# Three of six expert tiles change their gather order: u and v rows of prompt tiles 1 and 2 fetched together, no mixed rows, first outputs turned through one bank in halves

## The chip, the cores and the metric

The kernel runs on one core of one Trainium2 chip. The metric is the device time of one execution in microseconds (us), and the profile is one execution of the same program with the hardware profiler on. Engines are named as in the profile: PE (matrix products), PEld (its weight loads), DVE (elementwise work, reductions, the row dot products), ACT (activations, copies out of PSUM), POOL (issues the indirect gathers and does little else here), SP (issues the plain loads of weights).

## The reference

Two layers are applied to 256 prompt tokens and 128 sample tokens (8 streams of 16). Each layer is a mixer (pooling, a gated MLP over chunks, differential attention) and then PEER, a layer of 16384 experts per layer of which each token uses 128. The part that matters here is PEER:

```python
q = (hf @ w_pq).reshape(n, PEER_HEADS, 2, PEER_HALF)
s = jnp.einsum('nhjd,hjkd->nhjk', q, sub_keys)
sv, si = lax.top_k(s, PEER_TOPK)
...
tv, ti = lax.top_k(cand, PEER_TOPK)
eidx = jnp.take_along_axis(cidx, ti, axis=-1)        # 128 experts of each token
gate = jax.nn.softmax(tv, axis=-1)
...
a = jnp.einsum('tkd,td->tk', u_tab[eidx], hx)        # one dot product a fetched u row
w = gate * jax.nn.gelu(a, approximate=False)
out = jnp.einsum('tk,tkd->td', w, v_tab[eidx])       # weighted sum of the v rows
x = x + gt2 * out
```

A row of u or of v is 1024 float32 numbers, 4 KB.

## The kernel before

**Tiles and units.** The 384 tokens of a layer are three tiles of 128 tokens, one a partition: tile 0 is the sample, 1 and 2 the prompt; tiles 3, 4, 5 are the same in layer 1. A *front* is everything of a layer but the experts: `front(0)` sample and `front(1)` prompt in layer 0, `front(2)` and `front(3)` the same in layer 1. `front(2)` needs the finished output of tile 0, `front(3)` those of tiles 1 and 2.

**Rows.** One gather instruction on POOL fetches one row for each of the 128 tokens. The table `uv` holds u and v of an expert side by side. A `u` or `v` entry takes 4 KB a partition (L479, L484), an `f` entry the 8 KB pair (L475). All land in one ring of 18 slots of 4 KB (`ring`; an `f` entry takes two slots, `pair`). POOL waits before each issue until the old holder of the slot is used up.

**Two ways of a tile.** A *turned* tile has 128 `u` entries (DVE forms a dot product with each, L847), then one GELU for all, a transposition of the 128x128 weights into `Wd`, and 128 `v` entries, which PE sums in batches of four (L1333): for `v` PE needs neither DVE nor ACT. A *fused* tile has 128 `f` entries, each worked off alone: DVE dot product of the u half (L847), ACT GELU of that one column (L556), DVE writes a diagonal matrix of weights into one of three buffers (L857), PE multiplies it with the v half and adds up in two PSUM banks (L1318). Before, tiles 4 and 5 are fused, the other four turned.

**The order of work.** `ORDER` lists the 1280 entries (512 `u`, 512 `v`, 256 `f`); its index p is called the position. Every engine walks through it in `gathers(to)`, and the steps of a front are put between by hand: `tick(n, k)` runs an engine's gathers up to position `tick_at(n, k)` and then the front's step k follows, on each engine at the same position. `SPAN[n]` is the stretch of positions over which the steps of `front(n)` are spread by their `COST`. Instructions of an engine run in the order written. In a fused stretch DVE does at position p the dot product of p and then the diagonal of p-1, and PE multiplies p-1 there:

```python
if p < END and ORDER[p][0] in "uf":      # DVE
    dot(p)
if p and ORDER[p - 1][0] == "f":
    diagonal(ORDER[p - 1][1])
...
if p and ORDER[p - 1][0] == "f":         # PE
    weigh_one(p - 1)
```

A step `T_PQ + u` (one of 16 a front) is on PE the product with a weight chunk (L1544) and `scores(u - 1)` (L1533), on ACT the copies of both out of PSUM, and on DVE `topk(u - 1)`, five operations that wait for the copied scores (L1065 to L1072). A step `T_OUT + c` (one of 8) is on PE the product L1516 and on DVE two operations with its result (L1053, L1054). The squares and norms before them (`norm`) go PE, ACT, DVE, PE in the same way (L915 to L920).

**Before** the positions run: `u` of tile 0 and `v` of tile 0; the last 24 `v` alternate with the first 24 `u` of tile 1; `u` of tile 1; 112 `u` of tile 2 alternate with 112 `v` of tile 1; `v` of tile 2, whose last 24 alternate with 24 `u` of tile 3; the rest of `u`, then `v` of tile 3; `f` of tile 4, `f` of tile 5. `front(1)` has positions 0 to 209, `front(2)` 385 to 728 (beside the alternating rows and `v` of tile 2), `front(3)` 795 to 1000 (beside tile 3). The choice of the experts of tile t+1 is spread over what is left before it (`experts`).

**Outputs.** After a tile ACT copies the sum from PSUM (`outputs`), PE transposes it in eight pieces (`turn_outputs`) and DVE adds it to x (`y_residual`); for tiles 0 to 3 sum and transposition use the same banks 2 and 3.

Of the kernel before, what the change touches and what calls it, by code (L numbers as in the profile page):

```python
# [18 lines left out]
KD = D // P  # L19
# [64 lines left out]
NBATCH = P // 4  # L84
LAG = 16
HEAD = 104

# [4 lines left out]

def mixed(x, y):
    return [e for pair in zip(x, y) for e in pair]


FUSED = (4, 5)
TURNED = tuple(t for t in range(TILES) if t not in FUSED)
# [4 lines left out]
ORDER = []  # L103
for _l in range(DEPTH):
    _t = 3 * _l
    if _l:
        ORDER += rows("u", _t, P - HEAD, P) + rows("v", _t, 0, P) + rows("f", _t + 1, 0, P) + rows("f", _t + 2, 0, P)
        continue

    ORDER += rows("u", _t, 0, P) + rows("v", _t, 0, HEAD) + mixed(rows("v", _t, HEAD, P), rows("u", _t + 1, 0, P - HEAD))  # L110
    ORDER += rows("u", _t + 1, P - HEAD, P) + rows("u", _t + 2, 0, LAG) + mixed(rows("u", _t + 2, LAG, P), rows("v", _t + 1, 0, P - LAG))
    ORDER += rows("v", _t + 1, P - LAG, P)
    ORDER += rows("v", _t + 2, 0, HEAD) + mixed(rows("v", _t + 2, HEAD, P), rows("u", _t + 3, 0, P - HEAD))
END = len(ORDER)
# [5 lines left out]
OUT_AT = {AT["f" if t in FUSED else "v", t * P + P - 1] + 1: t for t in range(TILES)}  # L120
RES_AT = {p + (3 if t < TILES - 1 else 0): t for p, t in OUT_AT.items()}
RES_OF = {t: p for p, t in RES_AT.items()}
Y_BANK = (2, 2, 2, 2, 4, 2)
YT_BANK = (2, 2, 2, 2, 6, 6)
Y_FREE = (None, None, None, None, None, 3)

# [19 lines left out]
LEAD = 24  # L146
SPAN = ((0, 0), (0, FIRST_OF[T0[1]] - LEAD), (AT["u", 2 * P] + 1, AT["v", 2 * P] + HEAD - 16), (RES_OF[2] + 1, FIRST_OF[T0[3]] - LEAD))

# [32 lines left out]
def build(nc, a, o):  # L181

    ctx = ExitStack()
    with ctx:
# [135 lines left out]
        f_gelu, f_diag, f_pe = sem("f_gelu"), sem("f_diag"), sem("f_pe")  # L320
        v_pe, y_ev, y_pe, y_add = sem("v_pe"), sem("y_ev"), sem("y_pe"), sem("y_add")

# [164 lines left out]
        def _(act):  # L487
# [5 lines left out]
            def rsqrt(dst, src, size, taken):  # L493

                step(act.activation(dst, src, ACT.Ln, bias=cst[:, C_EPS:C_EPS + 1], scale=1.0 / size), taken)  # L495
                return act.activation(dst, dst, ACT.Exp, scale=-0.5)

            act.wait_ge(ld_first, 16 * 4)
            act.activation(cT[:], cT[:], ACT.Silu).then_inc(silu_done, 1)
            act.preload_act_table_set(LOG_EXP)  # L500
            act.wait_ge(line_pe, 1)
# [44 lines left out]
            def gelu(t):  # L546
                act.wait_ge(u_dot, (t + 1) * P)
                act.activation(adot[t % 3][:], adot[t % 3][:], ACT.Gelu).then_inc(gelu_done, 1)
                if t < T0[UNITS - 1]:
                    act.preload_act_table_set(LOG_EXP)  # L550

            def gelu_one(m):

                act.wait_ge(u_dot, m + 1)
                one = adot[m // P % 3][:, m % P:m % P + 1]
                act.activation(one, one, ACT.Gelu).then_inc(f_gelu, 1)  # L556

            def diagonals(t):
# [34 lines left out]
            def front(n):  # L593
# [16 lines left out]
                for u in range(ZN):  # L610
# [41 lines left out]
                    if u == 2 and g == 0:  # L652
                        act.wait_ge(lamdot, l + 1)
                        act.activation(lam[:, 0:2], lam[:, 0:2], ACT.Exp).then_inc(lamexp, 1)
                    if u == 14:
# [102 lines left out]
            def softmax(n, t, part):  # L758

                act.wait_ge(tvs_done, EP0[t] + part + 1)  # L760
                v = tvs[n == 0][:, part * PH // PARTS_OF[t]:(part + 1) * PH // PARTS_OF[t], :]
                act.activation(v, v, ACT.Exp).then_inc(texp_done, 1)

# [14 lines left out]
        def _(dve):  # L778
# [40 lines left out]
            def gathers(to):  # L819
                for p in range(at_[0], to):  # L820
# [6 lines left out]
                    if p in RES_AT:  # L827
                        y_residual(RES_AT[p])
                at_[0] = max(at_[0], to)
# [33 lines left out]

            def y_residual(t):

                dve.wait_ge(y_pe, t + 1)
                m = mods[t // 3]
                row = 5 * KD
                x = xg[int(t % 3 > 0)]
                if t % 3:  # L870
                    cols = slice((t % 3 - 1) * P, (t % 3) * P)
                    for k in range(KD):
                        src = ps[:, YT_BANK[t] + k // 4, k % 4 * P:(k % 4 + 1) * P]
                        ins = stt(x[:, k, cols], src, m[:, row + k, 0:1], x[:, k, cols], ALU.mult, ALU.add)
                    step(ins, y_add)
                    return
                y = ysb[0].rearrange("p (k b s) -> p k b s", k=KD, b=NB)
                src = ps[:, 2:4, :].rearrange("p v (k b s) -> p (v k) b s", k=4, b=NB)
                step(tt(y, src, m[:, row:row + KD, 1:C9].unsqueeze(3).broadcast_to([P, KD, NB, NS]), ALU.mult), chain)
                step(tt(x[:].rearrange("p k n -> p (k n)"), x[:].rearrange("p k n -> p (k n)"), ysb[0], ALU.add), y_add)  # L880

# [314 lines left out]
        def _(pe):  # L1196
# [54 lines left out]
            def gathers(to):  # L1251
                for p in range(at_[0], to):
                    if TOK_AT.get(p, 0) in FUSED:
                        tokens(TOK_AT[p])
                    if p and ORDER[p - 1][0] == "f":
                        weigh_one(p - 1)
                    if p in OUT_AT:
                        turn_outputs(OUT_AT[p])
                    if p in WT_AT:
                        turn_weights(WT_AT[p])  # L1260
                    if TOK_AT.get(p, 0) and TOK_AT[p] not in FUSED:
                        tokens(TOK_AT[p])
                    if p < END and ORDER[p][0] == "v" and ORDER[p][1] % 4 == 3:
                        batch(ORDER[p][1] // 4)
# [43 lines left out]
            def weigh_one(p):  # L1308
# [3 lines left out]
                f = FI[t] * P + i  # L1312
                if i == 0 and Y_FREE[t] is not None:
                    pe.wait_ge(y_add, Y_FREE[t] + 1)
# [21 lines left out]

            def turn_outputs(t):

                pe.wait_ge(y_ev, t + 1)
                for k in range(KD):  # L1340
                    ins = nc.tensor.transpose(ps[:, YT_BANK[t] + k // 4, k % 4 * P:(k % 4 + 1) * P], ysb[int(t % 3 > 0)][:, k * P:(k + 1) * P], idn)
                ins.then_inc(y_pe, 1)
# [332 lines left out]
```

## Time and profile before

| what | us |
|---|---|
| median of 3 runs (2439.34 to 2439.66) | 2439.59 |
| the profiled execution, its own time | 2438.66 |
| its span, first to last instruction | 2436.8 |
| busy: PE 1570.5, DVE 1450.4, POOL 1253.8, ACT 264.1 | |
| mean granted TensorE clock (1 is 2.4 GHz, 0.5 is 1.2 GHz) | 0.831 |
| read from HBM: 962.38 MB, 397 GB/s over the span | |

A busy share is the time in which an engine has an instruction running. The DMA share is the mean busy share of the 16 DMA engines, and GB/s what they moved. POOL's busy time is the issuing of gathers; the bytes move after that, in the DMA engines.

### The profile page before, as it was taken

How to read it: one execution, taken by the hardware profiler on the slowest of the kernel's cores; microseconds unless marked ns; L12 is line 12 of the kernel's file. 1: busy time of each engine (PE TensorE's matmuls, PEld its weight loads, DVE VectorE, ACT ScalarE, POOL GpSimd, SP SyncE). 2: the span in 40 equal slices, each digit the busy share in tenths (PEclk: the TensorE clock that was granted, in tenths of full speed). 3: DMA queues.
4: the chain of work that ended last, by engine and by line, in shares of the span. 5: the costliest groups of instructions: out<-in, count | busy, mean ns of one | idle time of the engine just before them, and what ended most of it. 6: DMA issues, size and time to landing. Idle time of an engine off the chain costs nothing.

```text
span 2436.8 us, 22449 instructions
## 1 busy us (share of the span) xinstructions
PE 1570.5 (64%) x7578; PEld 845.9 (35%) x7578; DVE 1450.4 (60%) x3496; ACT 264.1 (11%) x815; POOL 1253.8 (51%) x1345
## 2 busy tenths in 40 slices
PE   4888676695300166455665377399677777777776
PEld 2656564452000143123331056266222223322222
DVE  1225999736499945545351488915556668655655
ACT  1111211210000010100100021211000001000000
POOL 2111556666777666566567675645743333333331
PEclk8979887897655587577778688699789998999999
DMA  9998999999999999999999999999999999999997
GB/s 377 374 379 292 354 409 397 409 409 409 409 409 409 369 395 408 409 409 410 409 409 409 409 409 409 400 348 409 376 419 420 420 420 398 420 419 420 420 420 308
DMA packets 223145, 969.17 MB, mean 398 GB/s; under 512 B 25684, under 2 KB 26708, under 8 KB 183864
## 3 DMA queue, kind: packets, MB, share of 16 engines
q0 software_dynamic: 191104, 850.51, 87.0%
q1 hardware_dynamic: 31920, 117.22, 12.5%
q8 instruction: 62, 1.02, 0.2%
q14 instruction: 51, 0.42, 0.0%
q10 hardware_dynamic: 8, 0.01, 0.0%
HBM read 962.38 MB, written 5.27 MB: 397 GB/s over the span
## 4 chain that ended last, share of the span: by engine, by line
PE 33%; DMA 30%; DVE 22%; POOL 7%; issue 6%; ACT 1%; SPq 1%; DVEq 0%; POOLq 0%; ACTq 0%
DMA ring<-in_uv,eV 13%; PE ps L1318 13%; DVE ring L847 12%; DMA pair<-in_uv,eU 8%; PE ps L1333 6%; PE ps L1544 6%; POOL ring L484 5%; DMA ring<-in_uv,eU 5%; DMA wring<-in_win 2%; DVE dg L857 2%; PE ps L1516 2%; POOL ring L479 1%; PE ps L1376 1%; DMA wring<-in_wpq 1%; PE ps L1217 1%
## 5 line engine op out<-in xcount | busy, mean ns | idle before, releaser
L847 DVE CUSTOM_DVE_ANT_0 ring<-ring,ps 128x1024 f32<-128x1024 f32 x512 | 600.9, 1218 | 289.5 <-DMA ring<-in_uv,eU 196.5
L484 POOL DMA_INDIRECT ring<-in_uv,eV x512 | 490.3, 958 | 320.5 <-PE ps L1333 179.3
L479 POOL DMA_INDIRECT ring<-in_uv,eU x512 | 488.1, 953 | 251.0 <-DVE adot L847 115.2
L1318 PE MATMUL ps<-pair,dg 128*128 128x512 f32 x1024 | 497.7, 614 | 142.5 <-DVE dg L857 142.2
L1333 PE MATMUL ps<-ring,Wd 128*32 128x512 f32 x2048 | 341.5, 802 | 333.0 <-DMA ring<-in_uv,eV 328.6
L847 DVE CUSTOM_DVE_ANT_0 pair<-pair,ps 128x1024 f32<-128x1024 f32 x256 | 312.3, 1220 | 258.7 <-DMA pair<-in_uv,eU 223.9
L475 POOL DMA_INDIRECT pair<-in_uv,eU x256 | 242.7, 948 | 396.5 <-PE ps L1318 384.2
L1318 PEld LDWEIGHTS ps<-pair,dg 128*128 128x128 f32 x1024 | 178.2, 191 | 460.1 <-issue 459.6
L1333 PEld LDWEIGHTS ps<-ring,Wd 128*32 128x32 f32 x2048 | 72.2, 132 | 531.8 <-issue 527.8
L1544 PE MATMUL ps<-h,wring 128*128 128x128 f32 (+1 forms) x1024 | 196.3, 349 | 22.6 <-ACT h L589 16.0
L1544 PEld LDWEIGHTS ps<-h,wring 128*128 128x128 f32 x1024 | 165.6, 204 | 81.9 <-issue 59.8
L1376 PE MATMUL ps<-h,wring 128*128 128x128 f32 (+1 forms) x768 | 143.4, 348 | 30.0 <-DMA wring<-in_win 11.3
L1376 PEld LDWEIGHTS ps<-h,wring 128*128 128x128 f32 x768 | 126.7, 206 | 53.6 <-issue 34.1
L1065 DVE MAX8 sv<-sc 128x8 f32<-128x128 f32 x160 | 40.6, 287 | 174.0 <-ACT sc L491 172.2
L556 ACT ACTIVATE adot<-adot 128x1 f32<-128x1 f32 x256 | 51.8, 203 | 630.6 <-DVE adot L847 630.6
L457 POOL DMA_DIRECT2D wada<-in_wada x42 | 22.5, 536 | 184.0 <-PE ps L1217 184.0
L1516 PE MATMUL ps<-h,wring 128*128 128x128 f32 (+1 forms) x512 | 97.1, 347 | 16.5 <-ACT rs L495 10.8
L1516 PEld LDWEIGHTS ps<-h,wring 128*128 128x128 f32 x512 | 81.5, 200 | 46.0 <-issue 14.3
L857 DVE TENSOR_SCALAR dg<-cst,adot,gate 128x128 f32<-128x128 f32 x256 | 88.3, 345 | 4.2 <-ACT adot L556 2.2
L1296 PE MATMUL ps<-cst,eF 128*128 128x128 f32 x4 | 1.8, 438 | 126.4 <-DVE eU L1180 126.4
L1380 PEld LDWEIGHTS ps<-wring,h 128*128 128x128 f32 x576 | 68.0, 197 | 9.3 <-issue 8.2
L1380 PE MATMUL ps<-wring,h 128*128 128x128 f32 x576 | 69.2, 281 | 0.7 <-ACT vtok L491 0.7
(214 smaller groups left out, 1177.2 us busy)
## 6 DMA issues: line engine op xcount, KB each, us to landing
wada<-in_wada POOLq DMA_DIRECT2D x42, 1024.0 KB, 10.1
wring<-in_win SPq DMA_DIRECT2D x72, 512.0 KB, 7.0
wring<-in_wpq SPq DMA_DIRECT2D x64, 576.0 KB, 7.6
wring<-in_wout SPq DMA_DIRECT2D x32, 512.0 KB, 6.9
ring<-in_uv,eU POOLq DMA_INDIRECT x512, 13.2
ring<-in_uv,eV POOLq DMA_INDIRECT x512, 13.3
wada<-in_wada SPq DMA_DIRECT2D x6, 1024.0 KB, 13.8
wring<-in_ckT SPq DMA_DIRECT2D x8, 512.0 KB, 6.8
```

Of the source, the lines that this page charges most:

```text
L475: g.indirect_dma_start(pair[SLOT[p] // 2][:], None, a["uv"], bass.IndirectOffsetOnAxis(ap=eU[t % 3][:, i:i + 1], axis=0)).then_inc(ld_r[SL ...
L479: g.indirect_dma_start(ring[SLOT[p]][:], None, one_row, bass.IndirectOffsetOnAxis(ap=eU[t % 3][:, i:i + 1], axis=0)).then_inc(ld_r[SLOT[p] ...
L484: g.indirect_dma_start(ring[SLOT[p]][:], None, one_row, bass.IndirectOffsetOnAxis(ap=eV[t % 3][:, tok:tok + 1], axis=0)).then_inc(ld_r[SLO ...
L556: act.activation(one, one, ACT.Gelu).then_inc(f_gelu, 1)
L847: nc.vector.tensor_tensor_reduce(row, row, ps[:, 0:2, :].rearrange("p b d -> p (b d)"), 1.0, 0.0, ALU.mult, ALU.add, adot[t % 3][:, k:k + ...
L857: ts(dg[f % NDG][:], cst[:, C_ID:C_ID + P], adot[t % 3][:, i:i + 1], gate[t % 3][:, i:i + 1], ALU.mult, ALU.mult).then_inc(f_diag, 1)
L1318: ins = mm(ps[:, Y_BANK[t] + half, :], dg[f % NDG][:], pair[SLOT[p] // 2][:, D + half * 512:D + (half + 1) * 512], start=(i == 0), stop=(i ...
L1333: ins = mm(ps[QUAD * q:QUAD * q + QUAD, 2 + half, :], Wd[:, QUAD * q + c, :], ring[SLOT[at4[q]]][:, half * 512:(half + 1) * 512], start=(c ...
L1376: ins = mm(ps[:, 4 + u % 2, 0:N], weight("z", u, k), h[:, k, :], start=(k == 0), stop=(k == KD - 1))
L1380: ins = mm(ps[:, 4 + u % 2, i * P:(i + 1) * P], h[:, k, i * P:(i + 1) * P], weight("z", u, k), start=(k == 0), stop=(k == KD - 1))
L1516: ins = mm(ps[:, 4 + c % 2, 0:N], weight("out", c, k), h[:, k, :], start=(k == 0), stop=(k == KD - 1))
L1544: ins = mm(ps[:, 4 + u % 2, 0:N], weight("pq", u, k), h[:, k, :], start=(k == 0), stop=(k == KD - 1))
```

## The change

Tiles 1 and 2 become fused like 4 and 5, so that only the two sample tiles 0 and 3 stay turned. The alternating rows are gone: the positions are now `u`, `v` of tile 0, `f` of tile 1, `f` of tile 2, `u`, `v` of tile 3, `f` of tiles 4 and 5, in all 1024 entries of which 512 are `f`. `front(1)` gets positions 0 to 232, `front(2)` 368 to 496 (the last 16 rows of tile 1 and the first 112 of tile 2), `front(3)` 516 to 744. The outputs of tiles 0 and 1 are transposed in two halves through bank 7, since tiles 1 and 2 start at once to add up in banks 2 and 3; the second half waits for DVE to have read the first. ACT notes which table it holds, and where GELUs of single columns may have come between, it loads the table for Ln and Exp again before a front uses it. The instructions of the fronts are otherwise the same.

```diff
--- before.py
+++ after.py
@@ -82,35 +82,21 @@
 NFULL = 4 * 16
 NCAND = NFULL + 12 * 4
 NBATCH = P // 4
-LAG = 16
-HEAD = 104
 
 
 def rows(kind, t, a, b):
     return [(kind, t * P + i) for i in range(a, b)]
 
 
-def mixed(x, y):
-    return [e for pair in zip(x, y) for e in pair]
-
-
-FUSED = (4, 5)
+FUSED = (1, 2, 4, 5)
 TURNED = tuple(t for t in range(TILES) if t not in FUSED)
 TI = {t: i for i, t in enumerate(TURNED)}
 FI = {t: i for i, t in enumerate(FUSED)}
 NDG = 3
 
 ORDER = []
-for _l in range(DEPTH):
-    _t = 3 * _l
-    if _l:
-        ORDER += rows("u", _t, P - HEAD, P) + rows("v", _t, 0, P) + rows("f", _t + 1, 0, P) + rows("f", _t + 2, 0, P)
-        continue
-
-    ORDER += rows("u", _t, 0, P) + rows("v", _t, 0, HEAD) + mixed(rows("v", _t, HEAD, P), rows("u", _t + 1, 0, P - HEAD))
-    ORDER += rows("u", _t + 1, P - HEAD, P) + rows("u", _t + 2, 0, LAG) + mixed(rows("u", _t + 2, LAG, P), rows("v", _t + 1, 0, P - LAG))
-    ORDER += rows("v", _t + 1, P - LAG, P)
-    ORDER += rows("v", _t + 2, 0, HEAD) + mixed(rows("v", _t + 2, HEAD, P), rows("u", _t + 3, 0, P - HEAD))
+for _t in range(TILES):
+    ORDER += rows("f", _t, 0, P) if _t in FUSED else rows("u", _t, 0, P) + rows("v", _t, 0, P)
 END = len(ORDER)
 AT = {e: p for p, e in enumerate(ORDER)}
 FIRST_OF = {t: AT["f" if t in FUSED else "u", t * P] for t in range(TILES)}
@@ -118,11 +104,14 @@
 GELU_AT = {AT["u", t * P + P - 1] + 1: t for t in TURNED}
 WT_AT = {AT["v", t * P]: t for t in TURNED}
 OUT_AT = {AT["f" if t in FUSED else "v", t * P + P - 1] + 1: t for t in range(TILES)}
-RES_AT = {p + (3 if t < TILES - 1 else 0): t for p, t in OUT_AT.items()}
-RES_OF = {t: p for p, t in RES_AT.items()}
+HALVED = (0, 1)
+BACK_AT = {p + 2 * half: (t, half) for p, t in OUT_AT.items() for half in range(1 + (t in HALVED))}
+RES_AT = {p + 2 * half + (0 if t == TILES - 1 else 1 if t in HALVED else 3): (t, half) for p, t in OUT_AT.items() for half in range(1 + (t in HALVED))}
+RES_OF = {t: p for p, (t, half) in sorted(RES_AT.items())}
+BACK = {(t, half): sum(1 + (s in HALVED) for s in range(t)) + half + 1 for t in range(TILES) for half in range(1 + (t in HALVED))}
 Y_BANK = (2, 2, 2, 2, 4, 2)
-YT_BANK = (2, 2, 2, 2, 6, 6)
-Y_FREE = (None, None, None, None, None, 3)
+YT_BANK = (7, 7, 2, 2, 6, 6)
+Y_FREE = (None, None, None, 2, None, 3)
 
 
 SIZE = [2 if kind == "f" else 1 for kind, n in ORDER]
@@ -144,7 +133,7 @@
 
 FIRST = [0] + [7] * ZN + [6] + [9, 9, 12, 12, 24, 8] + [8] * KD + [20] + [11] * (2 * PH) + [6] * 8
 LEAD = 24
-SPAN = ((0, 0), (0, FIRST_OF[T0[1]] - LEAD), (AT["u", 2 * P] + 1, AT["v", 2 * P] + HEAD - 16), (RES_OF[2] + 1, FIRST_OF[T0[3]] - LEAD))
+SPAN = ((0, 0), (0, FIRST_OF[T0[1]] - LEAD), (FIRST_OF[2] - 16, FIRST_OF[3] - 16), (RES_OF[2] + 1, FIRST_OF[T0[3]] - LEAD))
 
 
 def tick_at(n, k):
...
@@ -492,12 +481,20 @@
 
             def rsqrt(dst, src, size, taken):
 
+                log_exp()
                 step(act.activation(dst, src, ACT.Ln, bias=cst[:, C_EPS:C_EPS + 1], scale=1.0 / size), taken)
                 return act.activation(dst, dst, ACT.Exp, scale=-0.5)
 
+            held = [None]
+
+            def log_exp():
+                if held[0] != LOG_EXP:
+                    act.preload_act_table_set(LOG_EXP)
+                held[0] = LOG_EXP
+
             act.wait_ge(ld_first, 16 * 4)
             act.activation(cT[:], cT[:], ACT.Silu).then_inc(silu_done, 1)
-            act.preload_act_table_set(LOG_EXP)
+            log_exp()
             act.wait_ge(line_pe, 1)
             step(copy(line[0:H, :], ps[0:H, 7, :]), line_ev)
             act.dma_start(line_d, line[0:H, :]).then_inc(st_line, 16)
@@ -546,14 +543,16 @@
             def gelu(t):
                 act.wait_ge(u_dot, (t + 1) * P)
                 act.activation(adot[t % 3][:], adot[t % 3][:], ACT.Gelu).then_inc(gelu_done, 1)
+                held[0] = None
                 if t < T0[UNITS - 1]:
-                    act.preload_act_table_set(LOG_EXP)
+                    log_exp()
 
             def gelu_one(m):
 
                 act.wait_ge(u_dot, m + 1)
                 one = adot[m // P % 3][:, m % P:m % P + 1]
                 act.activation(one, one, ACT.Gelu).then_inc(f_gelu, 1)
+                held[0] = None
 
             def diagonals(t):
 
...
@@ -676,6 +676,7 @@
                     act.wait_ge(mx_done, t + 1)
                     if i:
                         act.wait_ge(a_done, t)
+                    log_exp()
                     for u in range(2 * H):
                         ins = act.activation(lgs[k][:, u, :], lgs[k][:, u, :], ACT.Exp, bias=st[:, m + u:m + u + 1], accum_out=st[:, 16 + u:17 + u])
                     ins.then_inc(exp_done, 1)
...
@@ -861,23 +863,29 @@
                 dve.wait_ge(gelu_done, TI[t] + 1)
                 tt(adot[t % 3][:], adot[t % 3][:], gate[t % 3][:], ALU.mult).then_inc(w_done, 1)
 
-            def y_residual(t):
-
-                dve.wait_ge(y_pe, t + 1)
+            def y_residual(t, half):
+
+                dve.wait_ge(y_pe, BACK[t, half])
                 m = mods[t // 3]
                 row = 5 * KD
                 x = xg[int(t % 3 > 0)]
+                ks = range(4 * half, 4 * half + 4 if t in HALVED else KD)
+                last = half or t not in HALVED
                 if t % 3:
                     cols = slice((t % 3 - 1) * P, (t % 3) * P)
-                    for k in range(KD):
-                        src = ps[:, YT_BANK[t] + k // 4, k % 4 * P:(k % 4 + 1) * P]
+                    for k in ks:
+                        bank = YT_BANK[t] + k // 4 * (t not in HALVED)
+                        src = ps[:, bank, k % 4 * P:(k % 4 + 1) * P]
                         ins = stt(x[:, k, cols], src, m[:, row + k, 0:1], x[:, k, cols], ALU.mult, ALU.add)
-                    step(ins, y_add)
+                    step(ins, y_add if last else y_half)
                     return
-                y = ysb[0].rearrange("p (k b s) -> p k b s", k=KD, b=NB)
-                src = ps[:, 2:4, :].rearrange("p v (k b s) -> p (v k) b s", k=4, b=NB)
-                step(tt(y, src, m[:, row:row + KD, 1:C9].unsqueeze(3).broadcast_to([P, KD, NB, NS]), ALU.mult), chain)
-                step(tt(x[:].rearrange("p k n -> p (k n)"), x[:].rearrange("p k n -> p (k n)"), ysb[0], ALU.add), y_add)
+                n, bank = len(ks), YT_BANK[t]
+                flat = slice(ks[0] * P, ks[0] * P + n * P)
+                y = ysb[0][:, flat].rearrange("p (k b s) -> p k b s", k=n, b=NB)
+                src = ps[:, bank:bank + n // 4, :].rearrange("p v (k b s) -> p (v k) b s", k=4, b=NB)
+                step(tt(y, src, m[:, row + ks[0]:row + ks[0] + n, 1:C9].unsqueeze(3).broadcast_to([P, n, NB, NS]), ALU.mult), chain)
+                xs = x[:].rearrange("p k n -> p (k n)")[:, flat]
+                step(tt(xs, xs, ysb[0][:, flat], ALU.add), y_add if last else y_half)
 
             def spread(m, g, row, k0, k1):
 
@@ -1250,15 +1258,16 @@
 
             def gathers(to):
                 for p in range(at_[0], to):
-                    if TOK_AT.get(p, 0) in FUSED:
+                    ahead = p > 0 and "f" in (ORDER[p - 1][0], ORDER[min(p, END - 1)][0])
+                    if TOK_AT.get(p, 0) and ahead:
                         tokens(TOK_AT[p])
                     if p and ORDER[p - 1][0] == "f":
                         weigh_one(p - 1)
-                    if p in OUT_AT:
-                        turn_outputs(OUT_AT[p])
+                    if p in BACK_AT:
+                        turn_outputs(*BACK_AT[p])
                     if p in WT_AT:
                         turn_weights(WT_AT[p])
-                    if TOK_AT.get(p, 0) and TOK_AT[p] not in FUSED:
+                    if TOK_AT.get(p, 0) and not ahead:
                         tokens(TOK_AT[p])
                     if p < END and ORDER[p][0] == "v" and ORDER[p][1] % 4 == 3:
                         batch(ORDER[p][1] // 4)
@@ -1310,7 +1319,9 @@
                 m = ORDER[p][1]
                 t, i = m // P, m % P
                 f = FI[t] * P + i
-                if i == 0 and Y_FREE[t] is not None:
+                if i == 0 and t - 1 in HALVED:
+                    pe.wait_ge(y_ev, t)
+                elif i == 0 and Y_FREE[t] is not None:
                     pe.wait_ge(y_add, Y_FREE[t] + 1)
                 row_loaded(pe, p)
                 pe.wait_ge(f_diag, f + 1)
@@ -1334,11 +1345,14 @@
                                  start=(c == 0), stop=(c == NBATCH - 1), tile_position=(0, QUAD * q))
                 ins.then_inc(v_pe, 1)
 
-            def turn_outputs(t):
+            def turn_outputs(t, half):
 
                 pe.wait_ge(y_ev, t + 1)
-                for k in range(KD):
-                    ins = nc.tensor.transpose(ps[:, YT_BANK[t] + k // 4, k % 4 * P:(k % 4 + 1) * P], ysb[int(t % 3 > 0)][:, k * P:(k + 1) * P], idn)
+                if half:
+                    pe.wait_ge(y_half, t + 1)
+                for k in range(4 * half, 4 * half + 4 if t in HALVED else KD):
+                    bank = YT_BANK[t] + k // 4 * (t not in HALVED)
+                    ins = nc.tensor.transpose(ps[:, bank, k % 4 * P:(k % 4 + 1) * P], ysb[int(t % 3 > 0)][:, k * P:(k + 1) * P], idn)
                 ins.then_inc(y_pe, 1)
 
             def front(n):
```

## Rows read from the trace of the kernel before

**Rows 1.** Windows: us, busy (instructions) of each engine, PEclk, DMA share, GB/s.

```profile
604.00:750.00 146.00, 29.29 (x156) 7.18 (x148) 106.06 (x228) 1.02 (x1) 108.46 (x117) 0.61 1.03 409
750.00:900.00 150.00, 42.38 (x272) 31.44 (x276) 120.86 (x210) 11.32 (x26) 100.18 (x103) 0.64 0.99 387
...
1500.00:1769.00 269.00, 190.88 (x1033) 118.44 (x1033) 155.68 (x505) 39.12 (x113) 156.30 (x163) 0.80 1.00 386
...
2200.00:2400.00 200.00, 154.48 (x317) 53.51 (x316) 117.68 (x237) 16.02 (x79) 74.30 (x80) 1.00 1.01 420
```

**Rows 2.** Windows, same columns: steps T_PQ of `front(2)`.

```profile
1130.00:1255.00 125.00, 83.97 (x567) 48.26 (x559) 45.87 (x155) 12.14 (x36) 80.63 (x88) 0.79 1.03 409
```

**Rows 3.** Timeline of tile 5: start us, us, engine, what, idle before.

```profile
2199.36 0.94 POOL L475 DMA_INDIRECT pair<-in_uv,eU  x1 [1.55 <-PE ps L1318]
...
2200.49 1.22 DVE L847 CUSTOM_DVE_ANT_0 pair<-pair,ps 128x1024 f32<-128x1024 f32 x1 [1.00 <-DMA pair<-in_uv,eU]
...
2201.63 0.34 DVE L857 TENSOR_SCALAR dg<-cst,adot,gate 128x128 f32<-128x128 f32 x1
...
2201.86 0.94 POOL L475 DMA_INDIRECT pair<-in_uv,eU  x1 [1.56 <-PE ps L1318]
...
2202.12 1.95 PE L1318 MATMUL ps<-pair,dg 128*128 128x512 f32 x4 [0.54 <-DVE dg L857]
```

**Rows 4.** Timeline, POOL issues positions 189, 210, 256; between, DVE: tile 1's indices.

```profile
532.40 0.94 POOL L484 DMA_INDIRECT ring<-in_uv,eV  x1 [0.31 <-issue]
...
569.10 0.94 POOL L484 DMA_INDIRECT ring<-in_uv,eV  x1 [2.07 <-PE ps L1333]
...
591.47 0.37 DVE L1180 CAST eU<-eF 128x128 uint32<-128x128 f32 x1
...
633.57 0.94 POOL L484 DMA_INDIRECT ring<-in_uv,eV  x1 [0.30 <-issue]
```

**Rows 5.** Windows in tile 4, where the experts of tile 5 are chosen.

```profile
2010.00:2025.00 15.00, 7.43 (x13) 3.35 (x14) 14.18 (x20) 1.19 (x6) 2.28 (x3) 0.66 0.94 368
2000.00:2050.00 50.00, 32.68 (x69) 13.34 (x68) 41.44 (x77) 6.33 (x20) 18.33 (x18) 0.85 0.99 400
```

**Rows 6.** Timeline in tile 4: DVE's rows stop, go on; POOL seven issues (first, last).

```profile
2006.70 0.34 DVE L857 TENSOR_SCALAR dg<-cst,adot,gate 128x128 f32<-128x128 f32 x1
...
2015.93 1.22 DVE L847 CUSTOM_DVE_ANT_0 pair<-pair,ps 128x1024 f32<-128x1024 f32 x1
...
2063.42 0.99 POOL L475 DMA_INDIRECT pair<-in_uv,eU  x1 [0.72 <-PE ps L1318]
...
2073.72 0.94 POOL L475 DMA_INDIRECT pair<-in_uv,eU  x1 [0.78 <-PE ps L1318]
```

**Rows 7.** Timeline in `front(2)`: two products in a row, and a step T_PQ.

```profile
888.50 3.84 PE L1376 MATMUL ps<-h,wring 128*128 128x128 f32 x32
...
1159.00 0.39 PE L1533 MATMUL ps<-wring,q 128*128 128x128 f32 x2
...
1159.42 0.28 ACT L491 ACTIVATE sc<-ps 128x128 f32<-128x128 f32 x1
...
1159.73 0.29 DVE L1065 MAX8 sv<-sc 128x8 f32<-128x128 f32 x1 [4.54 <-ACT sc L491]
...
1161.57 1.22 DVE L847 CUSTOM_DVE_ANT_0 ring<-ring,ps 128x1024 f32<-128x1024 f32 x1
```

**Rows 8.** Page, DMA issues: count, KB each, median us to landing.

```profile
wring<-in_win SPq DMA_DIRECT2D x72, 512.0 KB, 7.0
wring<-in_wpq SPq DMA_DIRECT2D x64, 576.0 KB, 7.6
```

**Rows 9.** DVE groups of 803 to 1320 us: count, busy us, mean ns, idle.

```profile
L919 DVE TENSOR_TENSOR h<-h,rs 128x512 f32<-128x512 f32 x4 | 2.8, 688 | 0.6 <-ACT rs L496 0.6
...
L1054 DVE TENSOR_TENSOR x<-x,resid 128x128 f32<-128x128 f32 x8 | 2.3, 293 | 0.3
...
L1053 DVE TENSOR_TENSOR resid<-ps,mods 128x128 f32<-128x128 f32 x8 | 2.3, 288 | 5.0 <-PE ps L1516 5.0
```

More of the change, by code:

```diff
@@ L320, in build @@
         f_gelu, f_diag, f_pe = sem("f_gelu"), sem("f_diag"), sem("f_pe")
-        v_pe, y_ev, y_pe, y_add = sem("v_pe"), sem("y_ev"), sem("y_pe"), sem("y_add")
+        v_pe, y_ev, y_pe, y_add, y_half = sem("v_pe"), sem("y_ev"), sem("y_pe"), sem("y_add"), sem("y_half")
         one_row = a["uv"].rearrange("e (j d) -> (e j) d", j=2)
@@ L678, in front @@
                         act.wait_ge(a_done, t)
+                    log_exp()
                     for u in range(2 * H):
@@ L761, in softmax @@
                 v = tvs[n == 0][:, part * PH // PARTS_OF[t]:(part + 1) * PH // PARTS_OF[t], :]
+                log_exp()
                 act.activation(v, v, ACT.Exp).then_inc(texp_done, 1)
@@ L827, in gathers @@
                     if p in RES_AT:
-                        y_residual(RES_AT[p])
+                        y_residual(*RES_AT[p])
                 at_[0] = max(at_[0], to)
```

## The prediction

> **What bounds the kernel now.** I read the windows by stage first, because a busy share over the whole span mixes stages with different limits. From about 300 us on, the 16 DMA engines are busy nearly all the time: 409 GB/s where rows of 4 KB stream, 420 GB/s in the fused tile 5, at a DMA share of 1.01 to 1.03 [rows 1]. No other engine comes near: in tile 5 PE is busy 154.48 of 200 us and DVE 117.68. So where the stream is full, time is bytes over rate, and a change can only win by a better rate or by closing the holes. Two holes bear on it: 750 to 900 us with 387 GB/s and 1500 to 1769 us with 386 [rows 1]. Beside `front(2)` there is no hole: its steps T_PQ run at a full 409 GB/s [rows 2]. The second view is the timeline. It shows what a fused row is: a chain, DMA, DVE dot, DVE diagonal, PE, once every 2.50 us (two POOL issues), and POOL waits for PE to give the slot back [rows 3]. A `v` row needs only DMA and PE. That difference decides what follows, since a fused tile is now to run beside a front.
>
> **Part 1, bytes.** 256 pairs of 4 KB gathers become 256 gathers of 8 KB. Two of 524,288 bytes at 409 GB/s take 2.56 us; one fused entry takes 2.50 us [rows 1, 3]. 256 x 0.067 us is 17 us won, if the DMA engines bound both tiles; between 0 and 17.
>
> **Part 2, the hole at 750 us.** It lies between tiles 1 and 2, where DVE has to do dot products of `u` at full rate and choose experts; (409 - 387)/409 of 150 us is 8 us [rows 1]. In tile 1 fused, dot products come at half that rate and DVE has room. I take -8 (0 to -8). The other hole, beside `front(3)`, stays: tile 3 and that front are arranged as before, over 228 positions in place of 205. I take 0 for it (-8 to +8).
>
> **Part 3, experts in a fused tile.** Tile 2's experts are now chosen beside tile 1. The same is there for tile 5 beside tile 4: 400 in place of 420 GB/s over 50 us, 2.4 us, and a little after it [rows 5]. I take +3 (0 to 5).
>
> **Part 4, the start of tile 1.** Position 256 was issued at 633.57 us; as the bytes before it are the same, it is issued then again. POOL must have the indices of tile 1 by then, and queued behind that wait are all gathers. Before, they were there at 591.8 us. The last step T_PQ of `front(1)` moves from position 189 to 210, which was issued 36.7 us later: 628.5 us [rows 4]. Five us of margin, and about ten of gathers in flight: 0, bounds 0 to 10. The output in halves adds a semaphore round trip, with one row of DVE work between; the first fused rows wait only for ACT's copy out of the banks, and PE's half microsecond of idle time a row [rows 3] covers the rest: 0 (0 to 3). The table loads that ACT adds wait on ACT, which has little else; the GELUs queue behind them, and the three diagonal buffers let DVE and PE live with it: 0 (0 to 10).
>
> **Part 5, `front(2)` beside a fused tile; the main term.** Positions 368 to 496 now hold 128 fused rows and all of `front(2)`: 315 units of cost, so 2 rows to a step T_PQ and 1.6 to a step T_OUT. Summed work does not forbid it. A PE row in a hurry takes 1.72 us (six issue gaps in 10.30 us) [rows 6], a weight product 1.92 us (half of 3.84) [rows 7]: 128 x 1.72 + 42 x 1.92 + some 25 us for attention and norms (an estimate from those rows) is 326 us, against 385 us for the DMA engines, 128 x 2.50 and 65 for 27.5 MB of weights (26 chunks of 512 KB, 16 of 576, and the cached keys and values) [rows 3, 8].
>
> The order forbids it. At a step T_PQ, DVE stands before `topk` until PE has done the scores of that step. PE, after them, comes to a row whose diagonal DVE writes only after `topk` and after the next row's dot product. Each waits for the other once a step, and nothing of the ring helps, since the rows are there. One round:
> - PE product 1.92 us; from PE's scores over ACT's copy to `topk` 0.73 (1159.00 to 1159.73); `topk` 1.84 (to 1161.57) [rows 7].
> - DVE's dot to its diagonal 1.14 (2200.49 to 2201.63), the diagonal to PE 0.49 (to 2202.12) [rows 3]; two rows on PE 3.43 [rows 6].
>
> That is 9.55 us. The DMA engines need 2 x 2.50 and 1.40 for a weight chunk, 6.4 us. So 3.15 us lost a step, 50 us over 16 steps. In a step T_OUT the round is 1.92, two DVE operations 0.58 [rows 9], 1.63 as above and 1.63 rows 2.80, together 6.93 us, against 5.33 for DMA (1.63 rows and 512 KB): 13 us over 8 steps. Each norm holds DVE for four operations of 0.69 [rows 9], with PE idle from its sums to DVE's next diagonal: an estimate of 7 us each from these rows, 14 together (5 to 20). Attention's rendezvous cost 8 (0 to 20, by the same kind of row; the PE has some spare time there), choosing the experts of tile 3 another 3 as in part 3. What the ring holds comes off once: in tile 4 DVE left the rows from 2007.0 to 2015.9 [rows 6] and the DMA engines lost only 1.9 us of it, (420 - 368)/420 of 15 us [rows 5]: -8. Sum at full clock 80 us.
>
> Now the clock. In that same stop in tile 4 the granted clock went to 0.66, a mix of 2.4 and 1.2 GHz [rows 5], and beside `front(2)` it was 0.79 with PE busy two thirds of the time [rows 2]. In the round above PE is busy 5.7 of 9.55 us, less than that. With 0.79, PE's 5.7 us become 7.2 and its 4.7 in T_OUT 6.0: 24 and 10 us more, 34. Since part of the low level falls on idle time I take half, 17. Part 5 is +97 us; its bounds are 0 (no wait shows) and 209 (1.2 GHz throughout, second rival); within the case worked out they are 63 (full clock, norms 5, attention 0) and 132 (all 34 for the clock, norms 20, attention 20). Below nothing it can't go: no byte and no instruction of the front falls away.
>
> The Trainium skill has a rule that speaks against this change: "TensorE: Matmul & The Clock Gate", section "HAM oscillation — how this bites in real kernels". A loop in which matrix work alternates with long enough waits returns to the half-rate clock in every round, and so pays for it in every round. The drop to 0.66 after one long stop agrees with it. By that rule alone the sum would be that of the second rival, by the rows it is the one here.
>
> **Sum.** 2438.66 (profiled execution: span 2436.8 and 1.9 around it) - 17 - 8 + 3 + 97 = 2513.7 us. The median of the runs is 0.9 above that execution, which I add here and below, and round: 2514 us.
>
> **Rivals.**
> - *The DMA engines stay the bound*, the fused rows hide `front(2)` as `v` rows did. For it: the sum of work, 326 against 385 us, and the full stream beside `front(2)` before [rows 2]. Against: there the rows needed no DVE. Part 5 falls to 0: 2418 us, faster. It decides at 22 us of part 5, where the gains of parts 1 and 2 are used up.
> - *The clock stays at 1.2 GHz* in the rounds: PE's 5.7 and 4.7 us double, 91 and 38 us on top of 80: part 5 is 209 and the time 2627 us. Against: the longer round makes PE busier, and beside `front(2)` the mix was 0.79 [rows 2].
> - *Half hidden*: `topk` or the residual falls into time in which PE still has rows, as its queue is a row behind DVE; part 5 is 28 to 63, the time 2446 to 2481 us.
> - *About no change*: part 5 lies at 17 to 27.
>
> **How the numbers follow.** 0.2% of this time, about 5 us, is what a measurement can tell from no change. Rounds as worked out: 0.62. Half hidden: 0.12. Clock at 1.2 GHz: 0.08. These are slower, 0.82. DMA still the bound: 0.14, faster. No change: 0.04. The likeliest case has its own range, 2481 to 2550 (part 5 from 63 to 132). For 8 in 10 the first rival (0.14) and most of the second are left out: 2435 to 2585.
>
> **What the next profile would show.** If the steps are right: 420 GB/s in tile 1; then, from about 915 us (633.57 and 112 rows of 2.50), a stretch where the GB/s fall to some 330 and DMA's share to 0.8, lowest in the T_PQ steps; PE's wait at L1318 put down to DVE's diagonal, DVE's at L1065 to ACT's copy, each some 3 us at a time, and the granted clock under 1. Part 5 is the length of positions 368 to 496 less 385 us. The hole at 750 us is gone, the one beside `front(3)` is not. It is wrong if that stretch keeps 420 GB/s, or if the loss sits elsewhere: at the start of tile 1 (POOL waiting for DVE's indices), or on ACT.

## The result and the profile after

The changed kernel takes 2540.41 us (median of 4 runs, 2536.83 to 2541.91) against 2439.47 for the kernel before beside it: a ratio of 1.0406, 95% interval 1.0393 to 1.0418. It is slower by 101 us, on the forecast side, inside the forecast range, and 26 us above the predicted 2514. The span of the profiled execution went from 2436.8 to 2538.1 us.

The windows of the changed kernel by stage (us, busy time and instructions of PE, PEld, DVE, ACT, POOL, then granted clock, DMA share, GB/s):

```profile
630.00:850.00 220.00, 165.35 (x382) 58.85 (x383) 132.90 (x313) 17.34 (x82) 81.92 (x88) 0.98 1.01 420
850.00:930.00 80.00, 58.91 (x121) 23.31 (x120) 62.76 (x120) 9.37 (x35) 29.63 (x31) 0.89 0.94 382
920.00:1433.00 513.00, 390.13 (x1532) 219.06 (x1532) 254.85 (x646) 76.07 (x248) 121.07 (x129) 0.86 0.82 314
1200.00:1376.00 176.00, 120.80 (x411) 68.82 (x409) 70.74 (x201) 16.65 (x64) 30.85 (x33) 0.80 0.66 240
...
1478.00:1868.00 390.00, 286.42 (x1506) 195.67 (x1504) 266.88 (x700) 64.87 (x166) 243.52 (x257) 0.84 1.02 407
1868.00:2187.00 319.00, 243.64 (x532) 89.51 (x528) 209.05 (x457) 28.32 (x125) 121.85 (x128) 0.95 1.00 414
```

Read the last column downwards. Tile 1 alone runs at the 420 GB/s of tile 5 [rows 1], and the hole that lay at 750 us is gone. From 920 to 1433 us the stream falls to 314 GB/s: this is `front(2)` beside fused rows. It is worst in the T_PQ steps, 240 GB/s with a DMA share of 0.66, where PE is busy 120.80 of 176 us, DVE 70.74, and nobody full. Behind it, tile 3 and `front(3)` run at 407 GB/s, where the stretch with the hole, 1500 to 1769 us, had 386 [rows 1]; tile 4 takes 319 us where it took 317.

POOL's issues on the timeline date the positions (256, 368, 446, 478, 496, 512 and 768):

```profile
629.52 0.93 POOL L464 DMA_INDIRECT pair<-in_uv,eU  x1 [0.30 <-PE ps L1344]
...
920.27 0.99 POOL L464 DMA_INDIRECT pair<-in_uv,eU  x1 [8.68 <-PE ps L1329]
...
1193.69 0.93 POOL L464 DMA_INDIRECT pair<-in_uv,eU  x1 [0.79 <-PE ps L1329]
...
1371.06 0.94 POOL L464 DMA_INDIRECT pair<-in_uv,eU  x1 [8.65 <-PE ps L1329]
...
1432.60 0.94 POOL L464 DMA_INDIRECT pair<-in_uv,eU  x1 [1.69 <-PE ps L1329]
...
1478.38 0.94 POOL L468 DMA_INDIRECT ring<-in_uv,eU  x1 [0.78 <-PE ps L1329]
...
1867.95 0.94 POOL L464 DMA_INDIRECT pair<-in_uv,eU  x1 [0.30 <-issue]
```

Positions 368 to 496 took 512.3 us, where the DMA engines need 385 (the prediction's estimate): 127 us lost. The 32 positions 446 to 478 of the 16 T_PQ steps took 177.4 us, 11.1 a round. These are the times of the fetching: the ring holds nine pairs, so POOL issues a row up to nine rows before PE multiplies it. On PE itself the second and the last of the 16 products with a weight chunk are at

```profile
1233.61 1.95 PE L1558 MATMUL ps<-h,wring 128*128 128x128 f32 x16
...
1396.98 1.95 PE L1558 MATMUL ps<-h,wring 128*128 128x128 f32 x16
```

which makes 14 rounds of 11.7 us in the mean.

One round on the timeline (start us, us, engine, what, idle before):

```profile
1292.08 1.95 PE L1558 MATMUL ps<-h,wring 128*128 128x128 f32 x16
...
1293.86 0.39 PE L1547 MATMUL ps<-wring,q 128*128 128x128 f32 x2
...
1294.28 0.28 ACT L480 ACTIVATE sc<-ps 128x128 f32<-128x128 f32 x1
...
1294.59 0.29 DVE L1073 MAX8 sv<-sc 128x8 f32<-128x128 f32 x1 [6.47 <-ACT sc L480]
...
1296.43 1.22 DVE L849 CUSTOM_DVE_ANT_0 pair<-pair,ps 128x1024 f32<-128x1024 f32 x1
...
1297.58 0.34 DVE L859 TENSOR_SCALAR dg<-cst,adot,gate 128x128 f32<-128x128 f32 x1
...
1298.07 5.08 PE L1329 MATMUL ps<-pair,dg 128*128 128x512 f32 x8 [3.82 <-DVE dg L859]
...
1302.99 1.95 PE L1558 MATMUL ps<-h,wring 128*128 128x128 f32 x16
```

Both idle notes are of one circle: DVE waited 6.47 us for the scores (put down to ACT, which copies them, but ACT had waited for PE), and PE waited 3.82 us for the diagonal. From product to product it is 10.91 us, one of the shortest rounds; they go up to 12.5. The two rows on PE (x8) took 5.08 us; at full clock two rows are 3.43 [rows 6]. In the 14 rounds they take 5.06 to 6.71 us, 5.84 in the mean, although the wait before them is 3.8 to 3.9 us each time. The longest, and the granted clock (last but two) of the product and of the rows behind the wait in the round above:

```profile
1274.34 6.71 PE L1329 MATMUL ps<-pair,dg 128*128 128x512 f32 x8 [3.82 <-DVE dg L859]
```

```profile
1292.08:1294.30 2.22, 2.17 (x19) 1.97 (x17) 0.00 (x0) 0.24 (x2) 0.93 (x1) 1.00 0.96 299
1298.07:1300.50 2.43, 2.43 (x3) 1.14 (x4) 1.25 (x3) 0.20 (x1) 0.00 (x0) 0.50 0.60 248
```

So the product runs at 2.4 GHz and the rows begin at 1.2.

The sums of waits from 920 to 1440 us (who waits for whom: us in total, times, longest):

```profile
PE ps L1329 <- DVE dg L859: 120.1, 39, 9.5
DVE sv L1073 <- ACT sc L480: 102.2, 15, 7.8
ACT q L480 <- PE ps L1558: 102.0, 16, 7.3
DVE dg L859 <- ACT adot L554: 52.7, 21, 7.0
...
DVE resid L1061 <- PE ps L1530: 39.3, 8, 7.2
...
DVE pair L849 <- DMA pair<-in_uv,eU: 8.2, 6, 2.3
```

DVE waited 8.2 us for rows and 141.5 us for results of PE (102.2 and 39.3). The rows were there; the order was not.

### The profile page after: what moved, and what is told of

The parts are those of the page before. It is cut to its first block, busy times and chain, and to the rows that moved or that the text cites. A ratio compares the mean times of both kernels' runs of the same rounds, so it can differ in the third digit from the quotient of the medians.

```text
span 2538.1 us, 23101 instructions
## 1 busy us (share of the span) xinstructions
PE 1894.6 (75%) x7574; PEld 1006.9 (40%) x7574; DVE 1519.9 (60%) x3750; ACT 334.1 (13%) x1083; POOL 1006.8 (40%) x1089
## 4 chain that ended last, share of the span: by engine, by line
PE 45%; DMA 24%; DVE 19%; issue 7%; ACT 2%; POOL 2%; SPq 1%; DVEq 0%; POOLq 0%; ACTq 0%
PE ps L1329 27%; DMA pair<-in_uv,eU 13%; DVE ring L849 7%; PE ps L1558 5%; DMA ring<-in_uv,eV 4%; DMA ring<-in_uv,eU 3%; PE ps L1344 3%; DVE dg L859 3%; PE ps L1390 2%; DMA wring<-in_win 2%; POOL ring L473 1%; PE ps L1530 1%; DMA wring<-in_wpq 1%; DVE adot L849 1%; PE ps L1364 1%
## 5 line engine op out<-in xcount | busy, mean ns | idle before, releaser
L1329 PE MATMUL ps<-pair,dg 128*128 128x512 f32 x2048 | 1034.3, 641 | 343.4 <-DVE dg L859 342.7
L464 POOL DMA_INDIRECT pair<-in_uv,eU x512 | 486.2, 950 | 1003.4 <-PE ps L1329 970.3
L849 DVE CUSTOM_DVE_ANT_0 pair<-pair,ps 128x1024 f32<-128x1024 f32 x512 | 623.9, 1219 | 400.0 <-DMA pair<-in_uv,eU 322.8
L1329 PEld LDWEIGHTS ps<-pair,dg 128*128 128x128 f32 x2048 | 382.6, 202 | 955.7 <-issue 954.7
L468 POOL DMA_INDIRECT ring<-in_uv,eU x256 | 242.9, 949 | 165.5 <-DVE adot L849 97.2
L473 POOL DMA_INDIRECT ring<-in_uv,eV x256 | 244.9, 957 | 147.8 <-PE ps L1344 80.0
L849 DVE CUSTOM_DVE_ANT_0 ring<-ring,ps 128x1024 f32<-128x1024 f32 x256 | 297.1, 1217 | 9.5 <-DMA ring<-in_uv,eU 4.5
L554 ACT ACTIVATE adot<-adot 128x1 f32<-128x1 f32 x512 | 102.3, 202 | 1141.4 <-DVE adot L849 1141.2
L859 DVE TENSOR_SCALAR dg<-cst,adot,gate 128x128 f32<-128x128 f32 x512 | 176.5, 345 | 62.1 <-ACT adot L554 57.0
L1344 PE MATMUL ps<-ring,Wd 128*32 128x512 f32 x1024 | 145.2, 693 | 68.2 <-DMA ring<-in_uv,eV 68.2
L1225 PE MATMUL ps<-wada,cT 128*32 128x512 f32 x384 | 59.2, 712 | 11.9 <-DMA wada<-in_wada 11.9
```

Of the source, the lines that this page charges most:

```text
L464: g.indirect_dma_start(pair[SLOT[p] // 2][:], None, a["uv"], bass.IndirectOffsetOnAxis(ap=eU[t % 3][:, i:i + 1], axis=0)).then_inc(ld_r[SL ...
L468: g.indirect_dma_start(ring[SLOT[p]][:], None, one_row, bass.IndirectOffsetOnAxis(ap=eU[t % 3][:, i:i + 1], axis=0)).then_inc(ld_r[SLOT[p] ...
L473: g.indirect_dma_start(ring[SLOT[p]][:], None, one_row, bass.IndirectOffsetOnAxis(ap=eV[t % 3][:, tok:tok + 1], axis=0)).then_inc(ld_r[SLO ...
L849: nc.vector.tensor_tensor_reduce(row, row, ps[:, 0:2, :].rearrange("p b d -> p (b d)"), 1.0, 0.0, ALU.mult, ALU.add, adot[t % 3][:, k:k + ...
L859: ts(dg[f % NDG][:], cst[:, C_ID:C_ID + P], adot[t % 3][:, i:i + 1], gate[t % 3][:, i:i + 1], ALU.mult, ALU.mult).then_inc(f_diag, 1)
L1329: ins = mm(ps[:, Y_BANK[t] + half, :], dg[f % NDG][:], pair[SLOT[p] // 2][:, D + half * 512:D + (half + 1) * 512], start=(i == 0), stop=(i ...
```

## The experiments

All times are medians, ratios are to the kernel before beside them. The theory is that PE and DVE wait for each other once a step. The rivals are that PE has too much work beside fused rows, that the weight chunks come too late, and that the lower clock makes the loss.

**DVE's `topk` one step later in `front(2)`.** The same instructions in another place:

```diff
-                    if u:
-                        topk(u - 1)
+                    late = int(n == 2)
+                    if u > late:
+                        topk(u - 1 - late)
 ...
+                if n == 2:
+                    topk(2 * PH - 2)
                 topk(2 * PH - 1)
```

> The changed kernel, but in front(2) DVE does topk of a step T_PQ one step later, when its scores have long been copied. Nothing else moves. Theory (order: PE and DVE wait for each other once a step): DVE no longer waits for PE's scores, a round falls from 10.9 us to what DMA needs, 6.4 us, or up to 7 where the clock lags, 16 rounds: 60 to 72 us less, 2468 to 2480 us. Rival (PE has too much work beside the fused rows, or the weight chunks come too late): no work and no transfer is less, 2535 to 2545 us.

Measured 2463.45 us, ratio 1.0109 (1.0092 to 1.0126): 77 us less than the changed kernel. POOL's issues of positions 446 and 478 in it:

```profile
1197.45 0.94 POOL L464 DMA_INDIRECT pair<-in_uv,eU  x1 [1.89 <-PE ps L1332]
...
1299.77 0.94 POOL L464 DMA_INDIRECT pair<-in_uv,eU  x1 [2.79 <-PE ps L1332]
```

That is 102.3 us in place of 177.4. The gain of the whole run is more than the 60 to 72 us expected, which were counted from a round of 10.9 us, while the mean is 11.7. PE's second and last product of the 16, and the windows of the same fetching and of the rounds within it:

```profile
1232.79 1.95 PE L1561 MATMUL ps<-h,wring 128*128 128x128 f32 x16
...
1314.36 1.95 PE L1561 MATMUL ps<-h,wring 128*128 128x128 f32 x16
```

```profile
1197.00:1300.00 103.00, 88.96 (x409) 56.02 (x407) 70.99 (x198) 14.30 (x64) 30.28 (x33) 0.97 0.92 366
1237.00:1300.00 63.00, 60.03 (x286) 38.23 (x284) 49.12 (x150) 7.82 (x44) 20.79 (x23) 1.00 1.02 418
```

A round is 5.8 us in place of 11.7, with every product, row and weight chunk as before. In the rounds the DMA engines are full, 418 GB/s; a round is shorter than their 6.4 us because PE also works off rows that the ring had held. The 0.92 of the whole stretch comes from before 1237 us, where PE still is in the last steps T_OUT and the norm behind them; so it is in part chance that 102.3 us equals 16 rounds of 6.4. The theory stands, and too much work and late weights fall for the T_PQ steps.

**The residual of T_OUT one step later too.** On top of the edit above, DVE handles chunk c-1 at step c, and ACT's square follows it:

```diff
-                for c in range(KD):
-                    tick(n, T_OUT + c)
-                    dve.wait_ge(wo_pe, KD * n + c + 1)
+                for c in range(KD + int(n == 2)):
+                    if c < KD:
+                        tick(n, T_OUT + c)
+                    if n == 2:
+                        c -= 1
+                        if c < 0:
+                            continue
+                    dve.wait_ge(wo_pe, KD * n + c + 1)
 ... (the same on ACT)
```

> The kernel of the run with topk one step later, and in front(2) also the residual (DVE) and the square (ACT) of a step T_OUT done one step later. Theory (order): a round of T_OUT, 7.1 us there, falls to what DMA needs, 5.3: 8 x 1.8 = 14 us less than that kernel, 2445 to 2455 us. Rival (once topk is out of the way the rest of the loss is work, not waiting): 2460 to 2466 us.

Measured 2439.05 us, ratio 0.9997 (0.9987 to 1.0006): 24 us less than the run above, more than the 14 expected: on PE the eight products of T_OUT were 8.0 us apart there (1147.11 to 1203.08 us), not 7.1, and are 4.5 apart here (1142.15 to 1173.54), less than the 5.3 of the transfers for the same reason as above. So two moves within DVE's and ACT's own order take back the whole 101 us. The windows of this run for the part of the front before T_OUT, then for the fetching beside the T_OUT and the T_PQ steps (columns as above):

```profile
920.00:1115.00 195.00, 166.45 (x822) 97.31 (x821) 108.96 (x228) 44.20 (x129) 55.88 (x60) 0.91 0.94 372
1115.00:1170.00 55.00, 46.28 (x174) 25.42 (x173) 32.06 (x73) 9.59 (x29) 18.09 (x19) 0.97 1.02 419
1170.00:1273.00 103.00, 91.51 (x409) 56.98 (x407) 69.59 (x194) 13.97 (x63) 30.30 (x33) 0.95 1.01 412
```

419 and 412 GB/s in these steps, and a clock of 0.97 and 0.95, without anything done for the clock. What is still lost lies before them, at 372 GB/s.

**PE kept busy in its wait.** Four products of no use after the scores of each T_PQ step of `front(2)` in the changed kernel:

```diff
                     if u:
                         scores(u - 1)
+                        if n == 2:
+                            for _ in range(4):
+                                mm(ps[:, 7, :], ones, cst[:, 0:512], start=True, stop=True)
```

> The changed kernel, with four products of 128x512 of no use added on PE after the scores of each step T_PQ of front(2), into the unused bank 7; their sum at full clock, 3.4 us, fits into PE's wait of 3.8 us there. Theory with the clock as a part of the loss: PE stays at 2.4 GHz, the two rows of a round take 3.4 in place of about 5 us, 15 to 25 us less, 2515 to 2525 us. Rival (the order alone makes the round, the clock has no share): nothing or a few us more, 2538 to 2550 us.

Measured 2512.84 us, ratio 1.0302 (1.0284 to 1.0319): 28 us less, where 15 to 25 were expected, by adding work. A round of it and the window of its T_PQ steps:

```profile
1291.98 1.95 PE L1558 MATMUL ps<-h,wring 128*128 128x128 f32 x16
...
1293.99 3.60 PE L1564 MATMUL ps<-cst 128*128 128x512 f32 x8
...
1297.98 3.67 PE L1329 MATMUL ps<-pair,dg 128*128 128x512 f32 x8 [0.39 <-DVE dg L859]
```

```profile
1200.00:1348.00 148.00, 132.20 (x500) 73.19 (x499) 72.60 (x205) 16.67 (x64) 29.69 (x33) 0.98 0.78 287
```

The granted clock is 0.98 in place of 0.80, and the two rows take 3.67 us in place of 5.84 in the mean. A round is 9.5 us (products at 1291.98 and 1301.48 us; the second to the last, 1234.89 to 1368.01, give the same) in place of 11.7: the 2.2 us are those of the rows. So the clock is a part of the loss, but one that the waits cause: with it at 0.98 a round is still 3.1 us longer than its transfers, and DMA's share 0.78.

**`front(2)` over more rows.** It starts at position 304, and the experts of tile 2 are chosen in 256 to 304:

```diff
-SPAN = (..., (FIRST_OF[2] - 16, FIRST_OF[3] - 16), ...)
+SPAN = (..., (FIRST_OF[2] - 80, FIRST_OF[3] - 16), ...)
 ...
+        far = FIRST_OF[t] - LEAD - 60 * int(n == 1)
-        return b + LEAD + (FIRST_OF[t] - LEAD - b - LEAD) * (k + 1 - last) // 8
+        return b + LEAD + (far - b - LEAD) * (k + 1 - last) // 8
```

> The changed kernel, but front(2) is spread over positions 304 to 496 in place of 368 to 496; the choice of the experts of tile 2 is pressed into positions 256 to 304 to make room. Theory (a fixed wait in each step): each of the 64 rows that come in adds 1.72 us of PE time where DMA needs 2.50, so 64 x 0.78 = 50 us of the waits are covered, some 5 us lost again by the pressed choice: 2490 to 2505 us. Rival (the lower clock stretches every row beside the front to 2.5 us or more): nothing is covered, 2535 to 2550 us.

Measured 2508.74 us, ratio 1.0294 (1.0277 to 1.0311): 32 us less, against 35 to 50 expected. More rows a step cover a part of the fixed wait, as the theory has it; the rival that every row costs 2.5 us or more falls.

**Both late moves and the longer stretch together.**

> The kernel with topk, residual and square one step later, and front(2) over positions 304 to 496 with the choice of the experts of tile 2 pressed into 256 to 304. Theory: what is left of the waits (attention, norms, the table loads on ACT) is covered by the rows that come in; 2420 to 2435 us, below the kernel before the change. Rival (the pressed choice of experts and the GELUs behind ACT's front steps cost as much as is won): 2440 to 2455 us.

Measured 2431.61 us, ratio 0.9973 (0.9962 to 0.9983): 0.3% below the kernel before, between 7 and 8 us better than the two late moves alone.

**Tile 2 turned again.** The rows beside `front(2)` are then `u` and `v` rows, and only tile 1 keeps the change:

```diff
-FUSED = (1, 2, 4, 5)
+FUSED = (1, 4, 5)
 ...
-HALVED = (0, 1)
+HALVED = (0,)
-YT_BANK = (7, 7, 2, 2, 6, 6)
+YT_BANK = (7, 2, 2, 2, 6, 6)
```

> The changed kernel with tile 2 turned again (u rows, then v rows, not alternating) and tile 1 left fused, so that front(2) runs beside rows of 4 KB; its steps lie in positions 368 to 624. Theory (the loss is the fused rows beside a front, nothing else of the change): the loss of 120 us goes, half of the gain in bytes and the closed hole stay: 2425 to 2440 us. Rival (the missing alternation of rows costs too, as DVE has u rows and a front together and then none): 2445 to 2470 us.

Measured 2422.86 us, ratio 0.9935 (0.9919 to 0.9952): the best version of this study, 16.5 us below the kernel before and 2 us under the expected range. The missing alternation costs nothing that shows. The gain is not that of the fused rows alone: by the last run below some 11 us of it come from the rows that `front(3)` has beside it, and 5 to 6 are left for everything else, tile 1 fused and the closed hole at 750 us with it.

**`front(3)` over fewer rows,** first in the changed kernel, then in the version with tile 2 turned:

```diff
-SPAN = (..., (RES_OF[2] + 1, FIRST_OF[T0[3]] - LEAD))
+SPAN = (..., (RES_OF[2] + 24, FIRST_OF[T0[3]] - LEAD))
```

> The changed kernel, but front(3) is spread over 205 positions (539 to 744), as many as before the change, in place of 228. If the hole beside front(3) closed because the same work has more rows beside it: it opens again, 8 to 15 us more, 2548 to 2556 us. If it closed for another reason (no alternating rows, full ring at the start of tile 3): 2535 to 2545 us.

Measured 2547.19 us, but with runs from 2540.3 to 2549.72: 7 us more at the median, between the two expectations and scattered. The profiled execution is the fastest of the four; even in it tile 3 takes 402.1 us, 12.6 more than in the changed kernel (1478.38 to 1867.95), hidden in the total by some 12 us less elsewhere, 9 of them before tile 3:

```profile
1469.07 0.94 POOL L468 DMA_INDIRECT ring<-in_uv,eU  x1 [0.78 <-PE ps L1329]
...
1871.20 0.94 POOL L464 DMA_INDIRECT pair<-in_uv,eU  x1 [0.30 <-issue]
```

It was repeated where less else moves.

> The kernel with tile 2 turned, and front(3) spread over 205 positions in place of 228, as in the kernel before the change. If the hole beside front(3) depends on the rows that front(3) has beside it: 8 to 12 us more than without it, 2431 to 2435 us, lost in the second half of tile 3. If it was closed by something else: 2421 to 2425 us.

Measured 2434.33 us, ratio 0.9978 (0.9969 to 0.9987): 11 us more. POOL's issues of the first `v` row of tile 3 and the first of tile 4, in the version with tile 2 turned and then in this one:

```profile
1552.56 0.94 POOL L473 DMA_INDIRECT ring<-in_uv,eV  x1 [0.66 <-DVE adot L849]
...
1749.14 0.94 POOL L464 DMA_INDIRECT pair<-in_uv,eU  x1 [0.30 <-issue]
```

```profile
1553.20 0.94 POOL L473 DMA_INDIRECT ring<-in_uv,eV  x1 [0.31 <-issue]
...
1764.44 0.94 POOL L464 DMA_INDIRECT pair<-in_uv,eU  x1 [0.30 <-PE ps L1344]
```

196.6 us become 211.2, as forecast. POOL waits for PE's products of the `v` rows to free slots, 47.9 us in sum where it was 39.2, and the DMA engines fall from 405 to 375 GB/s in this stretch. The change gave `front(3)` 228 positions in place of 205, and that closed the hole.

## Why the prediction was right, point by point

| part | predicted us | measured us, how |
|---|---|---|
| 1 bytes | -17 | tile 1 at 420 GB/s in place of 409; tile 2's half is in part 5, which counts against 2.50 us a row |
| 2 hole at 750 us | -8 | gone: 420 GB/s from 630 to 850 us |
| 3 experts beside tile 1 | +3 | +7: (420 - 382)/420 of 80 us |
| 4 start of tile 1 | 0 | 0: position 256 at 629.52, 4 us earlier than before, and 420 GB/s from there |
| 5 `front(2)` beside fused rows | +97 | +127: 512.3 - 385 |
| hole beside `front(3)` | 0 | -13: before (409 - 386)/409 of 269 us, after (409 - 407)/409 of 390 us |

Together with positions 496 to 512, which took 45.8 us where 16 rows need 40 (+6, not foreseen), the measured column gives +102 with -17 for the bytes, which is taken over from the prediction and not measured; the span grew by 101.3. The 4 us by which position 256 came earlier are not in this sum, so it closes only to a few us.

The step that carried the forecast, two engines that wait for each other once a step, was right in its mechanism: shown by moving `topk` alone. Its pieces were right too: 0.73 us from scores to `topk` (1293.86 to 1294.59), 1.84 to the dot (to 1296.43), 1.15 and 0.49 to PE; and the round of 9.55 us at full clock is the 9.5 of the filler run. Only the wait of DVE, 6.47 us, was twice the 3 named. (Two slips in the sum weigh 1 us each: 2513.7 and 0.9 round to 2515, and the ring's cover is 7 us by its own rows, not 8.) What was mis-sized in it:
- *The clock in the rounds.* I took half of the 24 us for T_PQ. The round of 9.55 us became 11.7 in the mean, and the filler run gave back 28 us: the whole, not half. The loss of the 16 steps is 75 us (177.4 - 102.3), where I had 50 and 12; without the clock's 28 it is 47, so the wait itself was sized well.
- *T_OUT:* 24 us by the run with the residual late, where I had 13 and 5.
- *The rest of the front* (norms, attention, the ring's cover): what is left of 127 is 28 us, where I had 17. With both moves made, positions 368 to 496 still take 406 us (919.64 to 1325.87), 21 more than 385. They lie before T_OUT: 920 to 1115 us has 372 GB/s in that run, which is 22 us under 420. In the changed kernel DVE waited 52.7 us in sum, all of it before T_OUT, for GELUs that stand behind ACT's front steps and table loads, and 46 us in that stretch with both moves made; I had put these at 0 (0 to 10). How much of the 21 us is theirs was not tried and stays open.

The rule of the Trainium skill, "TensorE: Matmul & The Clock Gate", section "HAM oscillation — how this bites in real kernels", said that alternating work and waits return the array to the half-rate clock in every round. The trace agrees, in part of each round: a granted clock of 0.50 right behind the wait, and 5.06 to 6.71 us for two rows after a wait of 3.8, 3.67 without the wait; but the product behind them is again at full speed (1.95 us), so the rival in which 1.2 GHz holds throughout, 2627 us, was far off. The section, too, has the half rate for a part of a round only, so the prediction read too much into it where it took that rival from it.

The rival on the other side, that the fused rows hide the front, would have needed part 5 under 22 us. The run with both late moves shows how close it lies: there the rows do hide most of it, and the time is that of the kernel before. The half hidden case did not come.

The missed size that went the other way is the hole beside `front(3)`. I named the longer stretch, 228 positions for 205, and still put it at 0 (-8 to +8). The 23 more rows were worth 13 us here, and 11 us in the run made for it. It offsets nearly half of the 30 us by which part 5 was too small, so the total lies closer than its main term.

## What to carry to other kernels

Before a stream of work is laid beside another, follow one step through every engine's own order: if A waits for B and B for A once a step, the step costs the whole circle, and rows that lie ready in the ring do not help (DVE waited 8.2 us for rows and 141.5 for PE), however idle the engines look. The cure here, twice, was a consumer moved one step later in program order, at no cost in work. And a row form that is better alone (fused rows here, 420 GB/s for 409) is best kept away from steps that need the same engines: the version with one tile fused and one turned beat both kernels, though most of its gain over the kernel before is that of `front(3)`'s longer stretch.

## What was not expected of the hardware

Four matrix products of no use in a wait made the kernel 28 us faster, since the granted clock went from 0.80 to 0.98 and the two rows after the wait took 3.67 us in place of 5.84 in the mean. Taking the wait away did the same and more: with both moves the clock was 0.95 to 0.97 in those steps without filler.
